# LayerNorm's vectors loaded as single rows and spread over the partitions by products with ones; two constant matrices made on the chip

## The chip, the cores and the metric
The kernel runs on all 8 cores of one Trainium2 chip. Its time is the device time of the slowest core in microseconds (us), as the median of several runs.

## The reference
One decoder layer on x of 1 x 512 x 2048, all in fp32. One projection gives queries, keys, values, an attention gate, the input and the gate of a recurrent branch, and two merge gates. Cut to what matters:

```python
attn = sliding_window_attention(q, k, v, sinks, rel_bias)
y_attn = (attn * jax.nn.silu(g_attn)) @ w_attn_out
h = rg_lru(causal_depthwise_conv(x_rnn, conv_w, conv_b), w_r, b_r, w_i, b_i, lru_lambda)
y_rnn = (h * jax.nn.silu(g_rnn)) @ w_rnn_out
mixed = jax.nn.sigmoid(m_attn) * y_attn + jax.nn.sigmoid(m_rnn) * y_rnn
out = mixed @ w_out
return layer_norm(DEEPNORM_ALPHA * x + out, ln_g, ln_b)
```

LayerNorm takes the mean and the variance of a token over its 2048 features, then multiplies by ln_g and adds ln_b, two vectors of 2048 numbers.

## The kernel before
Each core computes 64 tokens of the output (OWN = 64). The recurrence runs over all positions up to its own tokens, so each core also projects the recurrent branch for its whole history of 512 positions, tile by tile of 128 channels (t = 0 to 15), in three fp32r products of high and low parts (L903 to L905). Everything else is computed for its own 64 tokens alone, in fp32: the tokens are the stationary operand (128 x 64), a weight row block of 128 x 1024 is the moving one. Such a block is a unit of 512 KB. Its two halves of 512 columns go to the two halves of the array's columns, and so to PSUM partitions 0 to 63 and 64 to 127 (own_unit, L940). So partition p < 64 of a result holds token p's features of one half, partition p + 64 those of the other. There are 208 such units, for the groups q, ga, gr, ma, at, mr, rn and out; "at", "rn" and "out" are the output projections of attention, of the recurrence, and of the whole.

The order of the work is written out once, in STEPS: steps ("A", u) for the first two recurrent tiles while the tokens arrive, ("K", u) for keys and values, (t, 0) to (t, 3) for t from 2 to 15, and ("T", 0) to ("T", 7) for the tail. In (t, 0) and (t, 2) TensorE computes half of recurrent tile t each, in (t, 0) also the gates of tile t - 1; in (t, 1) and (t, 3) it works through five or six weight units. ScalarE, VectorE and TensorE all loop over STEPS, so each engine's program is in this order. ScalarE makes a weight's high part (wx_high, L436), VectorE its low part (wx_low, L614); ScalarE takes the sigmoids of the gates and three further functions per tile.

All weights come over one queue, SyncE's, in the order of STREAM (L371), into a ring of 16 slots of 512 KB, `raw`. From the end of tile 15's projection on, 16 more slots (`raw_more`, in the place of the tokens' parts `xt`) take units too. Before an issue SyncE waits until the item that had the slot before is used up (slot_free), which for most items is a count of TensorE's finished items.

What the change touches:
- `lasting_sb`, loaded once early (L366, ahead of the seventh pair of token tiles), holds three 128 x 128 constants, the channels' parameters and a mask. The constants are the identity, half of identity plus its roll by 64, and half of identity minus that roll. The last two are used in the last two matmuls (L1108, L1109), which combine the moments of a token's two halves. The identity is used in all transposes and in the residual (L930).
- `ln_gb` (128 x 2 x 1024) holds ln_g and ln_b as seen by each partition: the one half of the features on partitions 0 to 63, the other on 64 to 127. GpSimd issues four broadcasts from memory for it once the attention is finished (L398 to L402). VectorE reads it in the last four instructions (L882, L889), after a wait for all four (L880).
- `sig_mr` takes the sigmoids of the merge gate "mr" (L497), first in step (13, 1). It and `ln_gb` lie where the attention's tiles lay before.
- `misc`, two banks of PSUM, is used by the attention, then by the transposes of the recurrent gate (L1066, last in step (7, 3)), and from step (13, 3) by the group "rn". Between them it is free.

Of the kernel before, what the change touches and what calls it, by code (L numbers as in the profile page):

```python
# [12 lines left out]
P = 128  # L13
# [52 lines left out]
STEPS = [(c, u) for c in "AK" for u in range(XU)] + [(t, j) for t in range(2, KT) for j in range(4)] + [("T", i) for i in range(len(TAIL))]  # L66

ATT = 3

ITEMS, STREAM = [], []  # L70
# [91 lines left out]
def hybrid_layer(nc, x_units, kv_units, wx_units, own_units, gate_units, lasting, passing, one_hot,  # L162
                 ln, out):
    with ExitStack() as ctx:
# [47 lines left out]
        lasting_sb = sb("lasting_sb", [P, LASTING])  # L212
        ident = lasting_sb[:, 0:3 * P].rearrange("p (a n) -> p a n", a=3)
        chan_sb = lasting_sb[:, 3 * P:3 * P + 8 * KT].rearrange("p (t n) -> p t n", n=8)
# [23 lines left out]
        ln_gb = sb("ln_gb", [P, 2, 2, CHUNK])  # L238
        sig_mr = sb("sig_mr", [P, 2, CHUNK])

        q_tok = g_rnn[:, 0, :]
# [50 lines left out]
        mixed_turned, mixed_kept = sem("mixed_turned"), sem("mixed_kept")  # L292
        last_landed = sem("last_landed")
        x_scaled = sem("x_scaled")
        stats_ready, mom_ready = sem("stats_ready"), sem("mom_ready")
# [31 lines left out]
        @block.sync  # L327
        def _(sp_eng):
            def slot_free(s):

                before = BEFORE_IT[s]
                if before is None:
                    return
                kind, a, b = before
                if kind == "x":
                    sp_eng.wait_ge(x_lo_ready, x_number(UK * a + 1))
                elif kind == "wx":
                    sp_eng.wait_ge(wx_lo_ready, wx_number(a, b))
                elif kind == "kv":
                    sp_eng.wait_ge(items_done, DONE["keys", a, 0])  # L340
                else:
                    sp_eng.wait_ge(items_done, DONE[before])

            for s, item in enumerate(STREAM):
                kind, a, b = item
                if kind == "x":
                    src = x_units[a]
                elif kind == "kv":
                    src = kv_units[a]
                elif kind == "wx":  # L350
                    src = wx_units[2 * a + b]
                else:
                    src = own_units[OWN_UNITS.index(item)]
                if s == 0:

                    for piece in range(2):
                        cols = slice(S * piece, S * piece + S)
                        sp_eng.dma_start(raw_of(("x", 0, 0))[:, cols], x_units[0][:, cols]).then_inc(first_landed[piece], 16)
                        cols = slice(0, UK * P) if piece == 0 else slice(UK * P, UNIT)
                        for t in range(2):  # L360
                            sp_eng.dma_start(raw_of(("wx", t, 0))[:, cols], wx_units[2 * t][:, cols]
                                             ).then_inc(first_landed[2 + 2 * piece + t], 16)
                if s < 3:
                    continue
                if item == ("x", 6, 0):
                    sp_eng.dma_start(lasting_sb[:, :], lasting).then_inc(lasting_landed, 16)  # L366
                if item == ("kv", 1, 0):
                    sp_eng.dma_start(passing_sb[:, :], passing).then_inc(passing_landed, 16)
                    sp_eng.dma_start(one_hot_sb, one_hot).then_inc(passing_landed, 16)
                slot_free(s)  # L370
                sp_eng.dma_start(raw_of(item), src).then_inc(landed_sem(item), 16)  # L371
                if kind == "kv" and a in (0, XU // 2):
                    t = int(a > 0)
                    sp_eng.dma_start(gate_raw[:, t, :], gate_units[t]).then_inc(gate_landed[t], 16)
                if kind == "wx" and b == 1 and a >= 2:
                    sp_eng.wait_ge(gate_lo_ready, a - 1)
                    sp_eng.dma_start(gate_raw[:, a % 2, :], gate_units[a]).then_inc(gate_landed[a % 2], 16)
            for p in range(2):
                sp_eng.wait_ge(normed, p + 1)
                sp_eng.dma_start(out[:, p, :], z[:, p, :]).then_inc(stored, 16)  # L380
            sp_eng.wait_ge(stored, 32)

        @block.gpsimd
        def _(pool):
# [12 lines left out]

            pool.wait_ge(attn_saved, 2)  # L398
            for n in range(2):
                for half in range(2):  # L400
                    pool.dma_start(ln_gb[OWN * half:OWN * half + OWN, n, :, :].rearrange("p a n -> p (a n)"),
                                   ln[n, half].partition_broadcast(OWN)).then_inc(last_landed, 16)  # L402

        @block.scalar
        def _(act):
# [83 lines left out]
            def group_sigmoid(g):  # L489
# [5 lines left out]
                elif kind == "mr":  # L495
                    act.wait_ge(attn_saved, 2)
                    A(sig_mr[:, p, :], own_bank[:, bank, :], ACT.Sigmoid).then_inc(bank_read[bank], 1)  # L497
# [11 lines left out]
            for step in STEPS:  # L509
# [60 lines left out]
                elif j == 1:  # L570
                    gate_sigmoids(KT - 1)
                    decays(KT - 1)
                    norm_root(KT - 1)
                elif j in (4, 5):
                    act.wait_ge(mixed_turned, j - 3)
                    turned_to(mixed_t[:, 8 * (j - 4):8 * (j - 3), :], gate_bank[:, j - 4, :]).then_inc(mixed_kept, 1)
                if step == (ATT, 0):
                    act.wait_ge(q_turned, 1)
                    A(q_t[:, :, :].rearrange("p a n -> p (a n)"), misc[:, 0, :], ACT.Copy).then_inc(q_saved, 1)
# [5 lines left out]
        def _(dve):  # L585
# [167 lines left out]
            def merge(p):  # L753
# [5 lines left out]
                V.tensor_tensor(mixed[:, p, :], mixed[:, p, :], sig_ma[:, p, :], ALU.add).then_inc(mixed_ready, 1)  # L759

            def sum_stats(p):
                dve.wait_ge(items_done, DONE["own", ("out", p), KT - 1])
# [3 lines left out]
            for step in STEPS:  # L766
# [40 lines left out]
                elif j == 1 and c != "T":  # L807
# [9 lines left out]
                    if c == ATT + 2:  # L817
                        own_probs(0)
                elif j == 2 and c != "T":
                    if c + 1 < KT:  # L820
                        wx_low(c + 1, 0)
# [57 lines left out]
            V.scalar_tensor_tensor(spread[:, 3:4], spread[:, 1:2], LN_EPS, spread[:, 2:3], ALU.add, ALU.add).then_inc(var_ready, 1)  # L879
            dve.wait_ge(last_landed, 64)  # L880
            for p in range(2):
# [11 lines left out]
        def _(pe):  # L893
# [31 lines left out]
            def residual(p):  # L925


                for k in (HK * p, HK * p + 4, HK * p + 1, HK * p + 5, HK * p + 2, HK * p + 6, HK * p + 3, HK * p + 7):
                    n, b = k % HK // 4, k % 4
                    mm(own_bank[OWN * n:OWN * n + OWN, bank_turn(("out", p))[0], b * P:b * P + P], x_own[:, k, :], ident[:, 0, :],  # L930
                       start=(b == 0), stop=False)
# [24 lines left out]
            def turn_blocks(bank, src):  # L956
                for b in range(4):
                    ins = turn(bank[:, b * P:b * P + P], src[:, b * P:b * P + P], ident[:, 0, :])
                return ins

            def turn_keys():
# [3 lines left out]
                for g in range(2):  # L965
                    cols, at = slice(g * P, g * P + P), g * KEYS
                    turn(misc[:, 1, at:at + WINDOW], kv_prev[:, cols], ident[:, 0, :])
                    ins = turn(misc[:, 1, at + WINDOW:at + KEYS], kv_own[:, cols], ident[0:OWN, 0, 0:OWN])
                ins.then_inc(k_turned, 1)

            def score(rd):
# [9 lines left out]
                ins.then_inc(scores_done, 1)  # L981

            def turn_probs(rd):
                if rd == 0:
# [4 lines left out]
                for j in range(4):  # L989
                    turn(misc[:, 0, j * P:j * P + P], probs[:, 4 * rd + j, 0:WINDOW], ident[:, 0, :])  # L990
                    ins = turn(misc[0:OWN, 1, j * P:j * P + P], probs[:, 4 * rd + j, WINDOW:KEYS], ident[:, 0, :])
                ins.then_inc(turned, 1)
# [15 lines left out]
            for step in STEPS:  # L1008
# [40 lines left out]
                if step == (2, 1):  # L1049
                    turn_keys()  # L1050
                if step == (ATT - 1, 3):
                    pe.wait_ge(*read_of(("q", 0)))
# [19 lines left out]
                for g, k in (TAIL[j] if c == "T" else BATCH[step]):  # L1072
                    kind, p = g
                    if k == 0 and kind == "rn":
                        pe.wait_ge(gr_saved, 2)
                    elif k == 0:
# [23 lines left out]
                if step == ("T", 0):  # L1100
                    recurrent_gates(KT - 1)
                    pe.wait_ge(x_scaled, 1)
                    for p in range(2):
                        pe.wait_ge(*read_of(("mr", p)))
                        residual(p)

            pe.wait_ge(mom_ready, 1)
            mm(misc[:, 0, 0:2], ident[:, 1, :], moments[:, :], start=True, stop=True)  # L1108
            mm(misc[:, 0, 2:3], ident[:, 2, :], moments[:, 0:1], start=True, stop=True).then_inc(mom_shared, 1)  # L1109

# [6 lines left out]
def bucket_one_hot():  # L1117
# [16 lines left out]
    return rows  # L1134


def half_constants():

    import numpy as np

    same = np.eye(P, dtype=np.float32)
    other = np.roll(same, OWN, axis=0)
    return np.ascontiguousarray(np.stack([same, 0.5 * same + 0.5 * other, 0.5 * same - 0.5 * other], axis=1))

# [62 lines left out]
```

## Time and profile before

| | |
|---|---|
| three runs | 447.75, 448.99, 471.67 us; median 448.99 us |
| profiled execution, its own time | 448.3 us |
| its span (slowest core, first to last instruction) | 446.5 us |
| spans of the eight cores | 443.7 to 446.5 us |
| granted TensorE clock | 0.994 to 0.996 of full speed |
| busy, share of the span | TensorE 96%, weight loads 54%, VectorE 44%, ScalarE 47%, GpSimd 2% |
| moved | 139.73 MB at a mean of 313 GB/s |
| transfers | 208 units, 32 weight and 8 key transfers of up to 512 KB, 16 gate tiles of 128 KB, LayerNorm 4 x 256 KB, constants 260 KB |

The span is that of one core from its first to its last instruction; the execution's time holds 1.8 us more, before and after it. An fp32 matmul shows as two instructions on TensorE, each with a weight load. A matmul's duration holds its way through the array, so neighbours overlap and their sum is more than the time that passes; the chain of work gives the time that passes. In the chain, "x24" counts instructions and their weight loads: 6 units are 24. SPq is SyncE's queue, which only issues transfers.

### The profile page before, as it was taken

The numbers are of one execution on the slowest core, as the hardware profiler recorded it, in microseconds if no ns is written. First come the engines' busy times: TensorE is split into PE (matmuls) and PEld (weight loads), VectorE is DVE, ScalarE is ACT, GpSimd is POOL, SyncE is SP. The second block draws the span as 40 slices with busy tenths as digits, with TensorE's granted clock in tenths as the row PEclk, the third lists the DMA queues.
The fourth block names the chain that finished last, engine by engine and source line by source line (L and its number), as shares of the span: only waits on it lengthen the run. The fifth ranks groups of instructions, "written<-read, shape, count | busy, mean of one in ns | idle before, by whom it ended". The sixth has DMA issues, their size and how long they took to land.

```text
span 446.5 us, 5029 instructions; the slowest of 8 cores (443.7 to 446.5 us)
## 1 busy us (share of the span) xinstructions
PE 429.2 (96%) x1920; PEld 241.3 (54%) x1920; DVE 195.1 (44%) x300; ACT 210.9 (47%) x277; POOL 7.2 (2%) x17
## 2 busy tenths in 40 slices
PE   8899999999999999999999999999999999998983
PEld 4674546565555555565656555655555555643321
DVE  3656644546726351534444342625252525443003
ACT  4534159644655554635364544455455555671000
POOL 0000030000000001000000000000000000000000
PEclk9999999999999999999999999999999999999997
DMA  7999999999999999999999999999999999999991
GB/s 225 314 322 342 326 294 307 330 345 335 318 320 348 336 310 300 342 327 343 338 305 322 325 328 295 309 306 321 313 316 304 310 331 317 338 344 327 326 305 54
DMA packets 41043, 139.73 MB, mean 313 GB/s; under 512 B 4683, under 2 KB 7276, under 8 KB 41020
## 3 DMA queue, kind: packets, MB, share of 16 engines
q1 hardware_dynamic: 40220, 137.27, 94.6%
q0 software_dynamic: 800, 2.15, 1.9%
q8 instruction: 15, 0.25, 0.3%
q14 instruction: 8, 0.07, 0.0%
HBM read 138.56 MB, written 0.84 MB: 312 GB/s over the span
## 4 chain that ended last, share of the span: by engine, by line
PE 80%; DMA 12%; DVE 3%; ACT 2%; SPq 2%; issue 1%; DVEq 0%
PE own_bank L940 30%; PE xr_bank L903 13%; PE xr_bank L904 11%; PE xr_bank L905 11%; PE misc L940 5%; DMA raw<-kv_units 4%; DMA raw<-own_units 4%; DMA raw<-x_units 3%; PE gate_bank L951 2%; PE gate_bank L953 2%; PE gate_bank L952 2%; SPq L371 1%; PE own_bank L921 1%; PE misc L980 1%; DVE kv_lo L609 1%
## 5 line engine op out<-in xcount | busy, mean ns | idle before, releaser
L940 PE MATMUL own_bank<-raw,x_own 128*64 128x512 f32 x512 | 115.4, 596 | 0.0
L903 PE MATMUL xr_bank<-xt,wx_hi 128*128 128x512 f32 x240 | 97.6, 407 | 2.3 <-DVE xt L604 2.3
L904 PE MATMUL xr_bank<-xt,wx_hi 128*128 128x512 f32 x240 | 94.2, 392 | 0.0
L905 PE MATMUL xr_bank<-xt,wx_lo 128*128 128x512 f32 x240 | 93.8, 391 | 0.0
L940 PEld LDWEIGHTS own_bank<-raw,x_own 128*64 128x64 f32 x512 | 34.8, 137 | 67.0 <-issue 66.6
L903 PEld LDWEIGHTS xr_bank<-xt,wx_hi 128*128 128x128 f32 x240 | 45.2, 188 | 33.6 <-issue 21.3
L622 DVE SCALAR_TENSOR_TENSOR xc<-xr_bank,lasting_sb,xc 128x511 f32<-128x511 f32 (+2 forms) x48 | 35.9, 748 | 46.2 <-ACT xc L444 45.0
L614 DVE TENSOR_TENSOR wx_lo<-raw,wx_hi 128x1024 fp32r<-128x1024 f32 x29 | 35.4, 1222 | 46.0 <-ACT wx_hi L436 45.9
L905 PEld LDWEIGHTS xr_bank<-xt,wx_lo 128*128 128x128 f32 x240 | 45.2, 188 | 10.0
L904 PEld LDWEIGHTS xr_bank<-xt,wx_hi 128*128 128x128 f32 x240 | 45.3, 189 | 8.5
L463 ACT ACTIVATE rec<-gate_bank,lasting_sb 128x512 f32<-128x512 f32 x16 | 11.0, 688 | 81.2 <-PE gate_bank L953 81.2
L636 DVE TENSOR_TENSOR drive<-drive,xc 128x512 f32<-128x512 f32 x16 | 11.1, 693 | 72.3 <-ACT drive L464 72.3
L444 ACT ACTIVATE xc<-xr_bank,lasting_sb 128x512 f32<-128x512 f32 x16 | 12.4, 774 | 61.9 <-PE xr_bank L905 61.9
L436 ACT ACTIVATE wx_hi<-raw 128x1024 fp32r<-128x1024 f32 x29 | 30.2, 1043 | 1.8 <-DMA raw<-wx_units 1.8
L940 PE MATMUL misc<-raw,h_own 128*64 128x512 f32 x128 | 28.9, 596 | 1.8 <-DVE h_own L660 1.8
L463 ACT ACT_TABLE_LOAD x16 | 20.5, 1283 | 0.3
L472 ACT ACT_TABLE_LOAD x16 | 20.5, 1283 | 0.3
L480 ACT ACT_TABLE_LOAD x16 | 20.5, 1283 | 0.3
L653 DVE TENSOR_TENSOR_SCAN norm<-rec,drive 128x512 f32<-128x512 f32 x16 | 19.6, 1225 | 1.7
L940 PEld LDWEIGHTS misc<-raw,h_own 128*64 128x64 f32 x128 | 8.7, 137 | 18.8 <-issue 16.1
L428 ACT ACTIVATE kv_hi<-raw 128x1024 fp32r<-128x1024 f32 x8 | 8.4, 1055 | 19.0 <-DMA raw<-kv_units 13.9
L940 PE MATMUL own_bank<-raw,mixed_t 128*64 128x512 f32 x64 | 15.0, 598 | 2.2 <-DMA raw<-own_units 2.0
(148 smaller groups left out, 411.3 us busy)
## 6 DMA issues: line engine op xcount, KB each, us to landing
raw<-own_units SPq DMA_DIRECT2D x192, 512.0 KB, 13.1
raw<-wx_units SPq DMA_DIRECT2D x30, 512.0 KB, 12.6
raw_more<-own_units SPq DMA_DIRECT2D x16, 512.0 KB, 15.0
raw<-kv_units SPq DMA_DIRECT2D x8, 512.0 KB, 17.7
raw<-x_units SPq DMA_DIRECT2D x7, 512.0 KB, 13.8
gate_raw<-gate_units SPq DMA_DIRECT2D x16, 128.0 KB, 15.4
ln_gb<-ln POOLq DMA_DIRECT2D x4, 256.0 KB, 10.4
raw<-wx_units SPq DMA_DIRECT2D x2, 384.0 KB, 6.9
```

What stands on the lines that cost most here:

```text
L436: A(split_of(t)[0][:, h, :], raw_of(("wx", t, h)), ACT.Copy).then_inc(wx_hi_ready, 1)
L444: A(xc[:, t % 2, :], xr_bank[:, t % 2, :], ACT.Identity, scale=chan_sb[:, t, 3:4], bias=chan_sb[:, t, 4:5]).then_inc(conv_begun, 1)
L463: A(rec[:, t % NR, :], gate_bank[:, 0, :], ACT.Sigmoid, bias=chan_sb[:, t, 5:6]).then_inc(sig_r_ready, 1)
L472: A(decay_sq[:, :], rec[:, t % NR, :], ACT.Exp, scale=scales[:, 2, t:t + 1]).then_inc(decay_sq_ready, 1)
L480: A(norm[:, :], norm[:, :], ACT.Sqrt).then_inc(norm_ready, 1)
L614: V.tensor_tensor(lo[:, h, :], raw_of(("wx", t, h)), hi[:, h, :], ALU.subtract).then_inc(wx_lo_ready, 1)
L622: V.scalar_tensor_tensor(xc[:, t % 2, back:S], xr_bank[:, t % 2, 0:S - back], chan_sb[:, t, 3 - back:4 - back], xc[:, t % 2, back:S], ALU. ...
L653: V.tensor_tensor_scan(norm[:, :], rec[:, t % NR, :], drive[:, t % NR, :], 0.0, ALU.mult, ALU.add).then_inc(scan_done, 1)
L903: mm(bank, hi, xt[:, k, 0, :], start=(k == 0), stop=False)
L904: mm(bank, hi, xt[:, k, 1, :], start=False, stop=False)
L905: return mm(bank, lo, xt[:, k, 0, :], start=False, stop=(k == KT - 1))
L940: ins = mm(bank[rows], tokens[:, k, :], weights[:, CHUNK * n:CHUNK * n + CHUNK], start=(k == 0 and kind != "out"), stop=(k == last))
```

## The change
The four broadcasts of `ln` go. GpSimd fills a tile `ones` (128 x 64), then loads four rows of 4 KB: ln_g's two rows onto partitions 0 and 64 of `sig_mr`'s place, ln_b's onto the same partitions of the second half of `ln_gb`. In step (9, 1) TensorE spreads ln_g (spread_rows(0)), in step (9, 3) ln_b (spread_rows(1)): four matmuls each, with a row of ones as the stationary operand (1 x 64) and a row of 512 numbers as the moving one, from partition 0 or 64 to the lower or the upper half of the partitions of one of `misc`'s two banks. After each, ScalarE copies `misc` (128 x 1024) to its half of `ln_gb`, at the end of its steps (9, 2) and (9, 3). The first product of "rn" waits for the second copy, the first sigmoid of "mr" for the second spread. The host lays `ln` out as two times two rows.

Of the three constants only the identity is still loaded (`lasting_sb` from column 256 on, 132 KB). VectorE makes the other two from it in step (8, 2), ahead of the low part of the next weights, in five instructions and two waits for its own results (half_constants).

```diff
@@ sync
-                    sp_eng.dma_start(lasting_sb[:, :], lasting).then_inc(lasting_landed, 16)
+                    sp_eng.dma_start(lasting_sb[:, 2 * P:LASTING], lasting).then_inc(lasting_landed, 16)
@@ gpsimd
             pool.wait_ge(attn_saved, 2)
+            pool.memset(ones[:, :], 1.0).then_inc(ones_ready, 1)
             for n in range(2):
-                for half in range(2):
-                    pool.dma_start(ln_gb[OWN * half:OWN * half + OWN, n, :, :].rearrange("p a n -> p (a n)"),
-                                   ln[n, half].partition_broadcast(OWN)).then_inc(last_landed, 16)
+                for p in range(2):
+                    pool.dma_start(ln_rows[n][OWN * p:OWN * p + 1, :, :].rearrange("p a n -> p (a n)"), ln[n, p:p + 1, :]
+                                   ).then_inc(ln_landed, 16)
@@ scalar
                 elif kind == "mr":
-                    act.wait_ge(attn_saved, 2)
+                    act.wait_ge(ln_spread, 2)
...
+                if c == LN and j in (2, 3):
+                    act.wait_ge(ln_spread, j - 1)
+                    A(ln_gb[:, j - 2, :, :], misc[:, :, :], ACT.Copy).then_inc(ln_saved, 1)
@@ vector
+            def half_constants():
+                half, low, high = halves[:, 1, :], halves[:, 1, 0:OWN], halves[:, 1, OWN:P]
+                V.tensor_scalar(half, ident, 0.5, None, ALU.mult).then_inc(halves_ready, 1)
+                dve.wait_ge(halves_ready, 1)
+                V.tensor_tensor(halves[:, 0, 0:OWN], low, high, ALU.add)
+                V.tensor_tensor(halves[:, 0, OWN:P], low, high, ALU.add)
+                V.tensor_tensor(low, low, high, ALU.subtract).then_inc(halves_ready, 1)
+                dve.wait_ge(halves_ready, 2)
+                V.tensor_scalar(high, low, -1.0, None, ALU.mult).then_inc(halves_ready, 1)
...
                 elif j == 2 and c != "T":
+                    if c == KT // 2:
+                        half_constants()
...
-            dve.wait_ge(last_landed, 64)
+            dve.wait_ge(ln_saved, 2)
@@ tensor
+            def spread_rows(n):
+                if n == 0:
+                    pe.wait_ge(ones_ready, 1)
+                    pe.wait_ge(ln_landed, 64)
+                    pe.wait_ge(gr_saved, 2)
+                else:
+                    pe.wait_ge(ln_saved, 1)
+                for half in range(2):
+                    rows = slice(OWN * half, OWN * half + OWN)
+                    for p in range(2):
+                        row = slice(OWN * p, OWN * p + 1)
+                        ins = mm(misc[rows, p, :], ones[row, :], ln_rows[n][row, half, :], start=True, stop=True)
+                ins.then_inc(ln_spread, 1)
...
+                if step in ((LN, 1), (LN, 3)):
+                    spread_rows(j // 2)
...
                     if k == 0 and kind == "rn":
-                        pe.wait_ge(gr_saved, 2)
+                        pe.wait_ge(ln_saved, 2)
...
+            pe.wait_ge(halves_ready, 3)
             pe.wait_ge(mom_ready, 1)
-            mm(misc[:, 0, 0:2], ident[:, 1, :], moments[:, :], start=True, stop=True)
-            mm(misc[:, 0, 2:3], ident[:, 2, :], moments[:, 0:1], start=True, stop=True).then_inc(mom_shared, 1)
+            mm(misc[:, 0, 0:2], halves[:, 0, :], moments[:, :], start=True, stop=True)
+            mm(misc[:, 0, 2:3], halves[:, 1, :], moments[:, 0:1], start=True, stop=True).then_inc(mom_shared, 1)
```

Here LN = 9, and ln_rows is (sig_mr, ln_gb[:, 1, :, :]).

## Rows read from the trace of the kernel before

**Rows 1.** The page, parts 1 and 2: busy time, and DMA's busy tenths.
```profile
PE 429.2 (96%) x1920; PEld 241.3 (54%) x1920; DVE 195.1 (44%) x300; ACT 210.9 (47%) x277; POOL 7.2 (2%) x17
...
DMA  7999999999999999999999999999999999999991
```

**Rows 2.** Waits of TensorE: who waited for what, us in total, times, longest.
```profile
PE xr_bank L903 <- DVE xt L604: 2.3, 3, 1.3
PE own_bank L940 <- DMA raw<-own_units: 2.0, 4, 1.4
...
PE misc L940 <- DVE h_own L660: 1.8, 1, 1.8
```

**Rows 3.** The chain that ended last, pieces in order: start us, us, what.
```profile
27.04 20.06 DMA raw<-kv_units
...
53.26 1.14 DVE kv_lo L609
...
67.11 0.23 PE xr_bank L903
...
97.82 1.45 PE misc L980 x16
99.27 5.30 PE own_bank L940 x24
...
153.15 1.01 PE misc L1002 x8
...
418.37 19.32 DMA raw<-own_units
```

**Rows 4.** The cores: span and granted clock of two of the eight.
```profile
core 1: 446.5 us, clock 0.994
...
core 3: 443.7 us, clock 0.995
```

**Rows 5.** DMA issues: number, size of one, median us from issue to landing.
```profile
ln_gb<-ln POOLq DMA_DIRECT2D x4, 256.0 KB, 10.4
...
lasting_sb<-lasting SPq DMA_DIRECT2D x1, 260.0 KB, 15.6
```

**Rows 6.** Windows: stretch, length, busy time by engine, PEclk, DMA share, GB/s.
```profile
165.00:175.00 10.00, 10.00 (x50) 6.61 (x48) 3.60 (x7) 2.46 (x4) 2.08 (x4) 1.00 1.01 316
175.00:185.00 10.00, 10.00 (x48) 6.00 (x46) 3.12 (x4) 5.82 (x9) 0.00 (x0) 1.00 1.03 296
```

**Rows 7.** Line 371, issues of 332.5 and of 337.0 us; landing of the first.
```profile
L371 SPq DMA_DIRECT2D raw<-own_units x1: 328/328/328, 332.5 to 332.5; - x1
...
DMA to landing us min/median/max: 7.7/7.7/7.7
...
L371 SPq DMA_DIRECT2D raw<-own_units x1: 328/328/328, 337.0 to 337.0; - x1
```

**Rows 8.** The page, part 5, two groups: busy us, mean ns of one | idle before.
```profile
L940 PE MATMUL own_bank<-raw,x_own 128*64 128x512 f32 x512 | 115.4, 596 | 0.0
...
L905 PE MATMUL xr_bank<-xt,wx_lo 128*128 128x512 f32 x240 | 93.8, 391 | 0.0
```

**Rows 9.** Tile misc, the scores' weight loads: ns min/median/max, first and last start.
```profile
L980 PEld LDWEIGHTS misc<-k_t,q_t x32: 129/133/133, 97.7 to 105.5; 64*64 64x64 f32 x32
```

**Rows 10.** Groups by shape on ScalarE and VectorE: busy us, mean ns.
```profile
L541 ACT ACTIVATE kv_prev<-misc 128x512 f32<-128x512 f32 x1 | 0.6, 597 | 4.8 <-PE own_bank L921 4.8
...
L603 DVE COPY x_own<-raw 128x128 f32<-128x128 f32 x7 | 1.6, 227 | 4.8 <-ACT xt L419 4.7
```

**Rows 11.** Timeline of ScalarE and VectorE: start us, us, instruction [idle before, what ended it].
```profile
226.79 1.23 DVE L614 TENSOR_TENSOR wx_lo<-raw,wx_hi 128x1024 fp32r<-128x1024 f32 x1 [3.47 <-ACT wx_hi L436]
...
247.71 1.04 ACT L436 ACTIVATE wx_hi<-raw 128x1024 fp32r<-128x1024 f32 x1
254.28 0.78 ACT L444 ACTIVATE xc<-xr_bank,lasting_sb 128x512 f32<-128x512 f32 x1 [5.54 <-PE xr_bank L905]
...
260.99 1.22 DVE L614 TENSOR_TENSOR wx_lo<-raw,wx_hi 128x1024 fp32r<-128x1024 f32 x1
```

More of the change, by code:

```diff
@@ L68 @@
 ATT = 3
+LN = 9
 ITEMS, STREAM = [], []
@@ L212, in hybrid_layer @@
         lasting_sb = sb("lasting_sb", [P, LASTING])
-        ident = lasting_sb[:, 0:3 * P].rearrange("p (a n) -> p a n", a=3)
+        halves = lasting_sb[:, 0:2 * P].rearrange("p (a n) -> p a n", a=2)
+        ident = lasting_sb[:, 2 * P:3 * P]
         chan_sb = lasting_sb[:, 3 * P:3 * P + 8 * KT].rearrange("p (t n) -> p t n", n=8)
@@ L239, in hybrid_layer @@
         sig_mr = sb("sig_mr", [P, 2, CHUNK])
+        ones = sb("ones", [P, OWN])
+        ln_rows = sig_mr, ln_gb[:, 1, :, :]
         q_tok = g_rnn[:, 0, :]
@@ L292, in hybrid_layer @@
         mixed_turned, mixed_kept = sem("mixed_turned"), sem("mixed_kept")
-        last_landed = sem("last_landed")
-        x_scaled = sem("x_scaled")
+        ones_ready, ln_landed, ln_spread, ln_saved = sem("ones_ready"), sem("ln_landed"), sem("ln_spread"), sem("ln_saved")
+        x_scaled, halves_ready = sem("x_scaled"), sem("halves_ready")
         stats_ready, mom_ready = sem("stats_ready"), sem("mom_ready")
@@ L929, in residual @@
                     n, b = k % HK // 4, k % 4
-                    mm(own_bank[OWN * n:OWN * n + OWN, bank_turn(("out", p))[0], b * P:b * P + P], x_own[:, k, :], ident[:, 0, :],
+                    mm(own_bank[OWN * n:OWN * n + OWN, bank_turn(("out", p))[0], b * P:b * P + P], x_own[:, k, :], ident,
                        start=(b == 0), stop=False)
@@ L957, in turn_blocks @@
                 for b in range(4):
-                    ins = turn(bank[:, b * P:b * P + P], src[:, b * P:b * P + P], ident[:, 0, :])
+                    ins = turn(bank[:, b * P:b * P + P], src[:, b * P:b * P + P], ident)
                 return ins
@@ L966, in turn_keys @@
                     cols, at = slice(g * P, g * P + P), g * KEYS
-                    turn(misc[:, 1, at:at + WINDOW], kv_prev[:, cols], ident[:, 0, :])
-                    ins = turn(misc[:, 1, at + WINDOW:at + KEYS], kv_own[:, cols], ident[0:OWN, 0, 0:OWN])
+                    turn(misc[:, 1, at:at + WINDOW], kv_prev[:, cols], ident)
+                    ins = turn(misc[:, 1, at + WINDOW:at + KEYS], kv_own[:, cols], ident[0:OWN, 0:OWN])
                 ins.then_inc(k_turned, 1)
@@ L989, in turn_probs @@
                 for j in range(4):
-                    turn(misc[:, 0, j * P:j * P + P], probs[:, 4 * rd + j, 0:WINDOW], ident[:, 0, :])
-                    ins = turn(misc[0:OWN, 1, j * P:j * P + P], probs[:, 4 * rd + j, WINDOW:KEYS], ident[:, 0, :])
+                    turn(misc[:, 0, j * P:j * P + P], probs[:, 4 * rd + j, 0:WINDOW], ident)
+                    ins = turn(misc[0:OWN, 1, j * P:j * P + P], probs[:, 4 * rd + j, WINDOW:KEYS], ident)
                 ins.then_inc(turned, 1)
@@ L1134, in bucket_one_hot @@
     return rows
[L1137 to L1143, printed above, removed]
 def kernel(x, w_in, conv_w, conv_b, w_r, b_r, w_i, b_i, lru_lambda, sinks, w_attn_out, w_rnn_out, w_out,
@@ L1182 @@
     sinks_o = np.repeat(np.asarray(sinks)[0][heads[0] + heads[1]].reshape(2, PAIRS), OWN, axis=0)
-    ln = c(np.stack([np.asarray(ln_g)[0], np.asarray(ln_b)[0]]).reshape(2, 2, 2, CHUNK).transpose(0, 2, 1, 3).reshape(2, 2, D // 2))
+    ln = c(np.stack([np.asarray(ln_g)[0], np.asarray(ln_b)[0]]).reshape(2, 2, D // 2))
     shared = {"kv_units": kv_units, "wx_units": wx_units, "own_units": own_units, "gate_units": gate_units}
@@ L1193 @@
         keep = (np.arange(CORES) > CORES - 1 - core).astype(np.float32)
-        lasting = np.concatenate([half_constants().reshape(P, -1), chan.reshape(P, -1), np.tile(keep, (P, 1))], axis=1)
+        lasting = np.concatenate([np.eye(P, dtype=np.float32), chan.reshape(P, -1), np.tile(keep, (P, 1))], axis=1)
         passing = np.concatenate([np.tile(key_valid, (P, 1)), sinks_o, table], axis=1)
```

## Prediction
> **What bounds the kernel now.** I read the page from the top, then the cores, then the matmul engine's waits, then the chain. The page [rows 1] shows two resources that are full at once: TensorE is busy for 429.2 us, 96% of the span, and the digits of the DMA engines stand at 9 in every slice but the first and the last. Busy shares don't say which of the two is worth something, so the waits have to. In all, TensorE waits 2.3 us for the first tokens' low parts, 1.8 us for the last scan and 2.0 us, in four pieces, for weights of the output projection [rows 2]. Between these it never waits for a transfer. The chain [rows 3] says the same in order of time: until 54.4 us it runs through transfers (the one issued at 27.04 us lands 20.06 us later, and ScalarE and VectorE turn it into the keys' parts, the last in 1.14 us from 53.26), then through TensorE with hardly a break, and at 418.37 us it jumps to the last weight unit, 19.32 us in flight, which lands at 418.37 + 19.32 = 437.7 us. So there are three stretches: start, bound by DMA; middle, bound by TensorE, with transfers queued behind each other and no one waiting for them; tail, bound by both to within 2.0 us. Core 1 is the slowest with 446.5 us; the others are up to 2.8 us shorter [rows 4] and have the same shape.
>
> **Removed: bytes.** The two LayerNorm vectors were loaded as four broadcasts of 256 KB [rows 5]; now four rows of 4 KB are loaded. That is 4 x 252 x 1024 B = 1.03 MB less. At the 316 and 296 GB/s of the two stretches that hold these loads [rows 6] it is 3.3 to 3.5 us of this core's DMA time; I take 3.3. The constants' load of 260 KB [rows 5] loses 128 x 256 x 4 B = 131 KB. At the same rates, this is 0.4 us. It stands ahead of the key units whose landing the chain follows, so these 0.4 us come off the start and off everything behind it: -0.4. (If VectorE's softplus work, which stands between that landing and the keys' part, were released by something else, it would be 0.)
>
> The 3.3 us are not on the path where they are saved: TensorE waits for no transfer between 54 and 418 us. What they can do is bring the later transfers forward. Slots of the ring are freed by TensorE, so the time of each issue follows TensorE, and the saving lives only as long as transfers are queued. The thinnest place that I found is at 337.0 us: the unit issued at 332.5 lands 7.7 us later, at 340.2, and the next is issued at 337.0 [rows 7]. The queue there is worth 3.2 us. It would be 3.3 + 0.4 us shorter, and TensorE's additions (below) make the issue later still, so the DMA engines run dry there for a moment. From then on transfers stand no more than 3.2 us better relative to TensorE than before. The tail needs 2.0 us for its stalls to go [rows 2], so 3.2 are enough: -2.0.
>
> **Added on TensorE: eight products.** spread_rows(0) stands ahead of the weights of step (9, 1), spread_rows(1) ahead of those of step (9, 3). Each has four matmuls, one row of ones (64 columns) by one row of 512, onto a quarter: array rows from 0 or 64, columns 0 to 63 or 64 to 127. One row in costs what 128 cost, if the time goes by the 512 columns streamed; nothing in the trace speaks against this. Price of one: a weight unit of the middle stretch has two such matmuls of 512 columns in fp32, one on each half of the columns, each issued as two instructions, and six units take 5.30 us in the chain [rows 3], 0.88 us a unit. The instructions of such units last 596 ns where the fp32r ones of the same 512 columns last 391 ns [rows 8], and those follow each other every 0.23 us in the chain [rows 3]. So an fp32 instruction holds its part of the array for about 0.23 + 0.20 = 0.43 us, a matmul for 0.86 us, and the unit's 0.88 us show that its two halves run at once.
>
> For quarters there are two rows. The scores (64*64 tiles, row group and column group both change) have eight matmuls of 192 columns in 1.45 us; at 0.86 x 192/512 = 0.32 us each, that is four pairs (1.29 us) and 0.16 us for changing the array's division. The second half of the value products is two 64*64 tiles on the same rows and different columns; all four matmuls of 256 columns take 1.01 us [rows 3], again two pairs of 0.43 us and 0.15 us. No row has two matmuls on the same columns and different rows, or four quarters at work. That gives the bounds of one spread_rows: four at once, 0.88 + 0.15 = 1.0 us; two at once, 1.9 us; one after the other, 4 x 0.86 + 0.15 = 3.6 us. There is one more limit: eight weight loads of 133 ns [rows 9], if they follow one another, fill 1.06 us. I take 1.1 us each, 2.2 us for both, because in both rows whatever stood on separate parts of the array overlapped; the ends, 2.0 and 7.2 us, stay for the range. This lies wholly on the path: +2.2.
>
> Row and rule: six units in 5.30 us are matmuls on the same 128 rows and different columns, and they overlap. The Trainium skill, in "TensorE: Matmul & The Clock Gate", Part 3 (Packing small matmuls), says that a weight load overlaps running matmuls only when its row group differs. Taken strictly, the second column half of spread_rows would wait for the first, which would give the two-at-once price, 1.9 us each. The 0.88 us of a unit disagree, so I let the row decide, and keep this as a rival. The Trainium skill, in "TensorEngine Tiling (Array Packing)", Key Properties, says that the four 64x64 tiles work independently and that changing the division drains the array; by it a spread would cost 1.0 us, and the 0.15 us left over in both rows agree with a drain of that size.
>
> **Added elsewhere.** ScalarE copies 128x1024 from PSUM twice. Half of that from PSUM takes 597 ns [rows 10], twice that is 1.2 us; the same size from SBUF takes 1.04 us [rows 11]. So 1.0 to 1.2 us each. The first follows the high part of the weights, which ends at 247.71 + 1.04 = 248.75 us; ScalarE then has 5.5 us free before 254.28 [rows 11]; TensorE wants it at 254.2 us, ahead of the second spread, so 4.2 us are left over. The second follows the high part of the convolved input; behind it is the next weights' high part, whose low part VectorE makes at 260.99 us only [rows 11]: hidden, and 1.1 us at the most on TensorE if not. VectorE's half_constants is five small instructions. A copy of 128x128 takes 227 ns [rows 10]; five of these, though three are on half as many elements, are 1.1 us, and they fit in the 3.5 us that VectorE is idle ahead of 226.79 [rows 11]: 0. GpSimd's fill of ones and its four smaller issues are on an engine that has nothing else to do, 60 us ahead of their use: 0. The new waits (sigmoid of the merge gate on ln_spread, first rnn product on ln_saved, the last pair of matmuls on halves_ready) are for things done tens of microseconds before: 0. SyncE issues as many transfers as before. Nothing at the end changes: the LayerNorm chain has the same instructions.
>
> **Sum.** 446.5 - 0.4 + 2.2 - 2.0 = 446.3 us of span. The profiled execution took 448.3 us, 1.8 more than its span; so 448.1 us. Its 448.3 lies between the two lower of the three times shown (447.75 and 448.99, the median), so I make no correction: 448.1 us. Each core's sum has the same form; a core at 443.7 us with smaller stalls comes to about 445, so core 1's like remains slowest.
>
> **Rivals.**
> *Quarters in pairs* (two tiles on the same columns, or two on the same rows, exclude each other): 3.8 instead of 2.2 us, 449.7 us. For it: no row shows more than two at once. Against: both kinds of pair that are shown overlap fully.
> *Quarters one after another*, the case that ends slower: the place is the two spreads, the price 7.2 us, less 0.4 and 2.0: +4.8 us, 453.1 us. It is slower than before from the point where a spread costs more than 1.2 us. Against it: the same two rows.
> *The tail keeps its stall*: the transfers end as late, relative to TensorE, as before, since a queue that runs dry at 337 us restarts slowly. Then the 2.0 us are not won: 448.3 - 0.4 + 2.2 = 450.1 us. It decides once the gain in the tail is under 2.0 of the possible 3.2 us.
> *DMA is the real bound* and TensorE's additions hide in its shadow: the end moves by all that was saved, 3.3 + 0.4: 444.6 us. Against: only 2.0 us of TensorE's time is spent waiting for weights.
>
> **Chances.** Forecast 0.60, pairs 0.17, one after another 0.07, stall kept 0.10, DMA bound 0.06. The range runs from 446.5 (the forecast with the lower bound of the spreads and half of the DMA case's gain) to 451.0 (pairs with part of the stall, and the second copy not hidden); only the serial case and a part of the DMA case lie outside. All cases are within 9 us of the present time, and 2% (about what a measurement of this kernel can tell from no change) is 9 us. So: faster 0.02, same 0.95, slower 0.03, the last two small ones for what I haven't seen.
>
> **What would show it.** Step "bytes": total bytes 1.16 MB lower; the landings between 172 and 188 us closer together. Step "start": the keys' matmul at 54.0 instead of 54.4 us. Step "spreads": misc<-ones in the chain, with 1.1 us for eight instructions; 1.9 or 3.6 tell the rivals. Step "tail": TensorE's wait for own_units gone, and the last transfer landing more than 2 us ahead of its matmul. Step "copies and constants": no new wait of TensorE near 230 to 270 us. Wrong it would be if TensorE got a new wait there, or if transfers near 337 us starved enough to stall it.

## The result and the profile after

| | before | changed |
|---|---|---|
| median of 23 runs | 470.97 us | 450.53 us |
| lowest | 447.75 us | 448.89 us |
| ratio of the two (below) | 1 | 1.0039 (95%: 1.0025 to 1.0053) |
| profiled execution, its span | 448.3 us, 446.5 us | 450.6 us, 448.8 us |
| mean of the eight cores' spans | 444.6 us | 446.5 us |
| bytes | 139.73 MB | 138.56 MB |

The two medians can't be compared: in 12 of the 23 runs before and in 7 of the 23 after, some cores had a lower granted clock than the others and the time was 20 us longer or more, so every ratio here leaves such runs out, and a mean over runs of the eight cores' spans also leaves out those with a core under 0.98. The ratio is a loss of 1.75 us (1.1 to 2.4), within 2%, but clear of noise. The forecast was 0.2 us faster than the execution profiled before, so the sign is wrong.

The page of the changed kernel, parts 1 and 2:

```profile
PE 431.5 (96%) x1936; PEld 242.4 (54%) x1936; DVE 195.9 (44%) x305; ACT 212.9 (47%) x279; POOL 7.2 (2%) x18
...
DMA  7999999999999999999999999999999999999981
...
DMA packets 40851, 138.56 MB, mean 309 GB/s; under 512 B 4747, under 2 KB 7468, under 8 KB 40828
```

TensorE has 16 more instructions and is busy 2.3 us longer than in [rows 1]; 1.17 MB less are moved, but all DMA digits but one are the same. The waits of TensorE, and two cores, as in [rows 2, 4]:

```profile
PE own_bank L964 <- DMA raw<-own_units: 2.6, 7, 0.9
...
PE misc L964 <- DVE h_own L671: 1.8, 1, 1.8
PE xr_bank L927 <- DVE xt L615: 1.1, 1, 1.1
```

```profile
core 1: 448.8 us, clock 0.994
...
core 3: 446.4 us, clock 0.994
```

The wait for the weights of the output projection, which was to go, is still there: 2.6 us where [rows 2] had 2.0. Over the eight cores it was 0.7 to 2.0 us before (mean 1.3) and is 0.4 to 2.6 us now (mean 1.1). The chain of the changed kernel:

```profile
242.64 1.02 PE misc L1019 x8
243.66 5.30 PE own_bank L964 x24
...
254.62 1.02 PE misc L1019 x8
255.64 5.30 PE own_bank L964 x24
...
421.10 18.86 DMA raw<-own_units
```

A set of four products takes 1.02 us and stands ahead of its units, whose own 5.30 us are as in [rows 3]. The last transfer is issued at 421.10 instead of 418.37 us and is in flight as long as before, 18.86 against 19.32 us. TensorE is later, and the transfers are later with it. The tile `ones` in the first set, forms and durations (LDWEIGHTS is a weight load):

```profile
L1019 PEld LDWEIGHTS misc<-sig_mr,ones x8: 127/130/131, 242.6 to 242.6; 1*64 1x64 f32 x8
L1019 PE MATMUL misc<-sig_mr,ones x8: 587/613/638, 242.6 to 243.1; 1*64 1x512 f32 x8
```

An instruction with one row in lasts 613 ns, as one with 128 rows does (596 ns, [rows 8]), and eight of them, four matmuls, pass in 1.02 us. At the prediction's 0.86 us for one matmul, that is four at once and 0.16 us more.

The added work of the other engines, timeline of VectorE and of ScalarE:

```profile
222.64 0.22 DVE L775 TENSOR_SCALAR lasting_sb<-lasting_sb 128x128 f32<-128x128 f32 x1
...
223.42 0.20 DVE L781 TENSOR_SCALAR lasting_sb<-lasting_sb 128x64 f32<-128x64 f32 x1
226.19 1.23 DVE L625 TENSOR_TENSOR wx_lo<-raw,wx_hi 128x1024 fp32r<-128x1024 f32 x1 [2.57 <-ACT wx_hi L444]
```

```profile
248.05 1.00 ACT L587 ACTIVATE ln_gb<-misc 128x1024 f32<-128x1024 f32 x1
254.66 0.78 ACT L452 ACTIVATE xc<-xr_bank,lasting_sb 128x512 f32<-128x512 f32 x1 [5.61 <-PE xr_bank L929]
...
258.36 1.00 ACT L587 ACTIVATE ln_gb<-misc 128x1024 f32<-128x1024 f32 x1
```

The constants are done by 223.62 us, and VectorE then still waits 2.57 us for the next weights. The first copy ends 5.6 us ahead of ScalarE's next work. Both lie in gaps, as forecast, and between 225 and 275 us TensorE has the same one wait (0.8 us, for ScalarE) before and after. The two windows that held the broadcasts, as in [rows 6]:

```profile
165.00:175.00 10.00, 10.00 (x48) 6.52 (x46) 3.23 (x6) 2.48 (x4) 2.05 (x5) 1.00 1.00 322
175.00:185.00 10.00, 10.00 (x48) 6.13 (x46) 3.49 (x5) 5.80 (x9) 0.00 (x0) 1.00 0.99 329
```

As much as before is moved there, or a little more, now with weights in the place of the broadcasts: the transfers do come forward. The question is where that went before the tail.

### The profile page after: what moved, and what is told of

It is laid out like the page before. It is cut to its first block, busy times and chain, and to the rows that moved or that the text cites. A ratio compares the mean times of both kernels' runs of the same rounds, so it can differ in the third digit from the quotient of the medians.

```text
span 448.8 us, 5071 instructions; the slowest of 8 cores (444.7 to 448.8 us)
## 1 busy us (share of the span) xinstructions
PE 431.5 (96%) x1936; PEld 242.4 (54%) x1936; DVE 195.9 (44%) x305; ACT 212.9 (47%) x279; POOL 7.2 (2%) x18
## 2 busy tenths in 40 slices
DMA packets 40851, 138.56 MB, mean 309 GB/s; under 512 B 4747, under 2 KB 7468, under 8 KB 40828
## 4 chain that ended last, share of the span: by engine, by line
PE 88%; DMA 6%; ACT 2%; DVE 2%; issue 1%; SPq 1%; DVEq 0%; ACTq 0%
PE own_bank L964 31%; PE xr_bank L927 14%; PE xr_bank L928 13%; PE xr_bank L929 13%; PE misc L964 5%; DMA raw<-own_units 4%; DMA raw<-x_units 2%; PE own_bank L945 2%; PE gate_bank L975 2%; PE gate_bank L977 2%; PE gate_bank L976 2%; PE misc L936 1%; PE misc L938 1%; PE misc L937 1%; PE misc L1004 1%
## 5 line engine op out<-in xcount | busy, mean ns | idle before, releaser
L647 DVE TENSOR_TENSOR drive<-drive,xc 128x512 f32<-128x512 f32 x16 | 11.1, 693 | 73.2 <-ACT drive L472 73.2
L964 PEld LDWEIGHTS misc<-raw,h_own 128*64 128x64 f32 x128 | 8.7, 137 | 18.8 <-issue 16.1
L964 PE MATMUL own_bank<-raw,mixed_t 128*64 128x512 f32 x64 | 15.4, 600 | 2.6 <-DMA raw<-own_units 2.6
```

Source lines behind the costliest of these rows:

```text
L964: ins = mm(bank[rows], tokens[:, k, :], weights[:, CHUNK * n:CHUNK * n + CHUNK], start=(k == 0 and kind != "out"), stop=(k == last))
```

## The experiments

Two theories. *Work conserved*, that of the prediction: transfers queue up from start to end, so what is saved at one place brings the transfers of the tail forward, by no more than is queued at the queue's thinnest place. *The queue forgets*: between the early surplus and the tail, each issue waits for TensorE to free a slot, and the queue runs down to a floor in any case; at the start of the tail, transfers stand as they always do relative to TensorE. Each experiment is compared with the kernel before, measured beside it.

**e1_constants: the constants alone.** The early load and half_constants as in the change, the broadcasts as before.

```diff
-                    sp_eng.dma_start(lasting_sb[:, :], lasting).then_inc(lasting_landed, 16)
+                    sp_eng.dma_start(lasting_sb[:, 2 * P:LASTING], lasting).then_inc(lasting_landed, 16)
...
+                    if c == KT // 2:
+                        half_constants()
```

> Only the constants' part of the change: 131 KB less in the early load, two constant matrices made by VectorE in step (8, 2), the LayerNorm broadcasts as before. Both theories below say the same: the start gains 0.3 to 0.5 us and nothing is added, so 0.4 us less than before (448.1 against 448.5 for the undisturbed runs of before). If VectorE's five instructions delayed something, there would be a new wait of TensorE near 225 to 235 us.

Measured: ratio 1.0002 (0.9987 to 1.0017), so 0.1 us slower, with 0.4 us faster inside the interval. The cores' mean span is 444.0 us, 0.6 less than in the profiled execution of before; but over all runs side by side it is 444.0 against 444.1 us, a difference of 0.1 (up to 0.4 by its interval). The part costs nothing, and little or nothing of the 0.4 us is gained.

**e2_bytes: the LayerNorm bytes alone.**

```diff
+            pool.memset(ln_gb[:, :, :, :], 1.0).then_inc(filled, 1)
+            pool.wait_ge(filled, 1)
             for n in range(2):
                 for half in range(2):
-                    pool.dma_start(ln_gb[OWN * half:OWN * half + OWN, n, :, :].rearrange("p a n -> p (a n)"),
-                                   ln[n, half].partition_broadcast(OWN)).then_inc(last_landed, 16)
+                    pool.dma_start(ln_gb[OWN * half:OWN * half + 1, n, :, :].rearrange("p a n -> p (a n)"),
+                                   ln[n, half:half + 1, :]).then_inc(last_landed, 16)
```

> Only the LayerNorm bytes: the four broadcasts become four rows of 4 KB onto partitions 0 and 64, the rest of the tile is filled with ones by GpSimd, and nothing is spread. So the scaling by ln_g and ln_b is left out for 126 of the 128 partitions; TensorE and ScalarE do exactly what they did before. Theory 'work conserved' (the prediction's): the 3.3 us of transfers saved at 170 us bring the tail's transfers forward and its stall of 1 to 2 us goes: 1 to 2.5 us faster. Theory 'the queue forgets': between 170 and 380 us issues are paced by TensorE and the queue drains to its floor in either kernel, so at 380 us the landings stand as before: within 0.5 us of before, tail stall kept at 1 to 2 us.

Measured: ratio 1.0003 (0.9987 to 1.0019). A gain of 0.6 us or more is outside the interval: 1.03 MB less, and no time. The wait of its slowest core for weights is still there:

```profile
PE own_bank L942 <- DMA raw<-own_units: 1.4, 4, 0.8
```

**e3_twice: the broadcasts issued twice.**

```diff
             pool.wait_ge(attn_saved, 2)
+            for n in range(2):
+                for half in range(2):
+                    pool.dma_start(ln_gb[OWN * half:OWN * half + OWN, n, :, :].rearrange("p a n -> p (a n)"),
+                                   ln[n, half].partition_broadcast(OWN)).then_inc(last_landed, 16)
+            pool.wait_ge(last_landed, 64)
...
-            dve.wait_ge(last_landed, 64)
+            dve.wait_ge(last_landed, 128)
```

> The LayerNorm broadcasts of before are issued a second time behind the first, at about 185 us: 1.05 MB more, some 3.4 us of transfer time. 'Work conserved': all of it arrives in the tail, 3 us slower (451.5). 'The queue forgets': landings late by 3 us near 200 us, by nothing at 300 us, and the time within 0.5 us of before.

Measured: ratio 1.0035 (1.0019 to 1.0052), 1.6 us slower. Neither number: work conserved said 3, forgetting said under 0.5. The eight cores' mean span is only 0.4 us longer (interval 0.1 to 0.7), so most of the 1.6 us is that the cores lie further apart and the slowest counts: their waits for weights are 0.2 to 3.7 us in the profiled execution, 0.7 to 2.0 in that of before.

**e4_late: the same broadcasts in the tail.**

```diff
             pool.wait_ge(attn_saved, 2)
+            pool.wait_ge(items_done, DONE["rec", KT - 1, 1])
```

> The same four broadcasts as before, but issued by GpSimd when the last recurrent tile's projection is done (about 380 us) instead of at 169 us. Same bytes in all. 'Work conserved': no change, within 0.5 us, since the queue never runs dry either way. 'The queue forgets': the 3.3 us were free at 169 us and are paid in full in the tail, 2.5 to 3.5 us slower (451 to 452).

Measured: ratio 1.0102 (1.0084 to 1.0120), 4.6 us slower with not one byte more. GpSimd issues them from 386 us on. Work conserved falls with this and with e2_bytes. The slowest core's wait, 3.4 us instead of 0.7 to 2.0:

```profile
PE own_bank L941 <- DMA raw<-own_units: 3.4, 8, 1.5
```

Over the cores it is 3.3 us in the mean, 2.0 more than before. The eight cores' mean span is 3.8 us longer (3.5 to 4.1). The rest, 1.8 us beyond what these waits show, stays open.

**f3_at_298: the same broadcasts at 298 us.**

```diff
             pool.wait_ge(attn_saved, 2)
+            pool.wait_ge(items_done, DONE["rec", 11, 1])
```

> The four broadcasts of before issued at about 298 us instead of 169. 'The queue forgets': saved or added transfers of 3.3 to 3.5 us fade at about 3 us in 100, and 80 us are left up to the tail: landings late by 3 us at 310 us, by about 1 at 377 us, and the time 0.5 to 1.5 us above before. 'Work conserved': no change.

Measured: ratio 1.0028 (0.9993 to 1.0064), 1.3 us slower, unclear by itself, between 169 us (nothing) and the tail (4.6 us). The eight cores' mean span is 1.4 us longer (0.9 to 2.0).

How the queue moves in these kernels: us from issue to landing of a weight transfer on SyncE's queue, mean of eight cores, for one and the same issue, counted in SyncE's order (in brackets, the mean time of that issue in the kernel before). Each column is one profiled execution. For f3_at_298 the six cores with a granted clock above 0.99 give the same to 0.1 us.

| issue | before | changed | e1_constants | e2_bytes | e3_twice | e4_late | f3_at_298 |
|---|---|---|---|---|---|---|---|
| 102 (149.5 us) | 13.9 | 14.3 | 13.2 | 13.2 | 13.7 | 13.0 | 13.7 |
| 120 (180.2 us) | 15.3 | 11.1 | 13.9 | 9.9 | 18.8 | 9.2 | 9.9 |
| 162 (246.6 us) | 12.3 | 9.5 | 10.9 | 9.3 | 15.4 | 9.0 | 9.6 |
| 187 (290.1 us) | 5.6 | 5.5 | 5.1 | 4.8 | 9.1 | 4.9 | 4.9 |
| 243 (377.2 us) | 7.7 | 7.6 | 7.2 | 7.3 | 8.2 | 6.7 | 10.0 |
| 256 (388.6 us) | 16.7 | 16.7 | 16.4 | 16.0 | 16.9 | 20.6 | 19.0 |

The same in the profile's own lines, on core 1: weights issued from 186 to 216 us and, behind the dots, from 286 to 336 us. First before, then e2_bytes, then e3_twice.

```profile
DMA to landing us min/median/max: 10.4/12.8/15.2
...
DMA to landing us min/median/max: 5.6/8.0/10.1
```

```profile
DMA to landing us min/median/max: 6.0/9.9/11.8
...
DMA to landing us min/median/max: 5.2/8.3/11.5
```

```profile
DMA to landing us min/median/max: 15.3/17.1/19.3
...
DMA to landing us min/median/max: 9.3/12.3/14.3
```

Without the broadcasts the transfers are 4 to 6 us quicker to land at 180 us, some 3 us at 247 us, and under 1 us at 290 us. Executions differ by up to 1.3 us before the broadcasts are even issued (first row); between e1_constants and e2_bytes, which start alike at 13.2 us, the saving is 4.0, 1.6 and 0.3 us. It shrinks not because it is handed on, but because the kernel before has by then run down its queue as well, from 15.3 to 5.6 us. Below 4.8 us in the mean none of these kernels gets at issue 187, whatever it has saved. That is a floor: e2_bytes has 2.5 earlier units in flight at that issue and before has 3.5, so it isn't an empty queue. What sets it was not measured.

Two more readings carry this. The issues don't move: e2_bytes makes issues 120, 162, 187 and 243 at 180.2, 246.6, 290.0 and 377.2 us, within 0.1 us of before, so a transfer that lands sooner doesn't let the next one start sooner. And the rate gives way. Core 0, windows as in [rows 6], before and then e2_bytes:

```profile
190.00:225.00 35.00, 35.00 (x157) 20.40 (x156) 13.14 (x19) 16.95 (x23) 0.00 (x0) 1.00 1.00 337
225.00:300.00 75.00, 74.17 (x324) 43.07 (x322) 30.19 (x43) 35.14 (x44) 0.00 (x0) 1.00 0.99 320
300.00:377.00 77.00, 77.00 (x337) 43.55 (x337) 33.41 (x49) 40.72 (x51) 0.00 (x0) 1.00 0.99 316
```

```profile
190.00:225.00 35.00, 35.00 (x156) 20.39 (x156) 12.40 (x19) 17.70 (x23) 0.00 (x0) 1.00 0.97 316
225.00:300.00 75.00, 74.17 (x325) 42.78 (x325) 30.19 (x43) 34.98 (x45) 0.00 (x0) 1.00 0.97 309
300.00:377.00 77.00, 77.00 (x338) 43.79 (x335) 33.71 (x49) 40.16 (x51) 0.00 (x0) 1.00 0.98 316
```

In the mean of eight cores it is 335, 321 and 316 GB/s before and 316, 311 and 316 in e2_bytes. Between 190 and 300 us before moves 1.4 MB more, which is its backlog being worked off; from 300 us on both move what TensorE uses up. So DMA engines that are busy for 0.97 to 1.00 of the time moved anything from 309 to 337 GB/s: a 9 in the digits is not a full queue.

The other way round, an addition at 185 us stays for longer (3.5 us more at 290 us), since it puts off the moment at which the queue is down to its floor, and has faded to 0.5 us at 377 us; an addition at 298 us is still 2.3 us at 377 us. The queue forgets at the speed at which its transfers outrun TensorE, here some 3 us in 90 us, and what is left when the tail begins is paid.

**f1_products: the products alone**, with the broadcasts as before and no copies.

```diff
+                if step in ((9, 1), (9, 3)):
+                    spread_rows(j // 2)
```

> The kernel before with the eight products of the change added at the same two places, from the broadcast tile's own rows, their results unused: no transfer is saved, nothing is copied. The trace of the changed kernel has 1.02 us for each set of four. 'The queue forgets': transfers follow TensorE through the middle, so the products shift everything by 2.0 us and the tail's stall stays: 2.0 us slower, about 449.5. 'The stall absorbs it': a later TensorE meets transfers that have landed meanwhile, and 1 to 1.3 us of the tail's mean stall go: 0.7 to 1 us slower.

Measured: ratio 1.0050 (1.0011 to 1.0090), 2.2 us slower. Its chain on core 0 (granted clock 0.995):

```profile
242.76 1.02 PE misc L995 x8
...
254.75 1.02 PE misc L995 x8
```

2.04 us of products and 2.2 us of time: they are paid in full. The interval is wide, and its lower end, 0.5 us, alone wouldn't exclude the rival. The eight cores' mean span does: it is 1.9 us longer (1.6 to 2.2).

**f4_one_row_group: all rows from partition 0.**

```diff
-                        row = slice(OWN * p, OWN * p + 1)
+                        row = slice(0, 0 + 1)
```

> As f1_products, but all four matmuls of a set take their rows from partition 0, so they stand on the same array rows, two on each half of the columns, instead of on the four quarters. If the quarters are what makes four run at once, a set takes 1.9 us instead of 1.02, and the kernel is 1.8 us slower than f1_products. If anything up to four overlapped by itself, it stays 1.0 us.

Measured in one profiled execution (451.2 us), from the chain:

```profile
244.14 1.87 PE misc L995 x8
...
256.98 1.87 PE misc L995 x8
```

1.87 us instead of 1.02: on the same rows two run at once (two times 0.86 us and 0.15), on the four quarters four. Its time, from a single run, is not used.

**f2_in_tail and g1_in_tail: the changed kernel with its products in the tail**, where TensorE waits anyway; the rows of ln_g land in `ln_gb` too.

```diff
-                if step in ((LN, 1), (LN, 3)):
-                    spread_rows(j // 2)
+                if step in (("T", 2), ("T", 6)):
+                    spread_rows(j // 6)
...
-                        ins = mm(misc[rows, p, :], ones[row, :], ln_rows[n][row, half, :], start=True, stop=True)
+                        ins = mm(xr_bank[rows, p, :], ones[row, :], ln_rows[n][row, half, :], start=True, stop=True)
...
-                if c == LN and j in (2, 3):
-                    act.wait_ge(ln_spread, j - 1)
-                    A(ln_gb[:, j - 2, :, :], misc[:, :, :], ACT.Copy).then_inc(ln_saved, 1)
+                if c == "T" and j in (2, 6):
+                    act.wait_ge(ln_spread, 1 + j // 6)
+                    A(ln_gb[:, j // 6, :, :], xr_bank[:, :, :], ACT.Copy).then_inc(ln_saved, 1)
```

> The changed kernel with the two spreads moved to where TensorE waits anyway: the first to the head of tail step 2, ahead of its 1.8 us wait for the last scan, the second to the head of tail step 6, ahead of its waits for weights; they go to the recurrent tile's banks, free by then. Both theories: the first product set costs nothing; the second costs 1.0 us less what it takes from the tail's stall (1.3 us in the mean over cores), so between -0.3 and +0.4 us against before and 1.5 to 2 us faster than the changed kernel. If a copy of ScalarE in the tail delayed the critical functions, 1 us more.

Measured: ratio 0.9967 (0.9928 to 1.0006).

> f2_in_tail once more, beside the changed kernel on the same chip, since its interval was wide. In its profile the wait for the last scan was 0.7 us instead of 1.8 and the wait for weights 0.1 us in the mean over cores instead of 1.3, so both products hide. Expected: between -0.7 and +0.2 us against before. If the gain of the early load is real (0.3 us in the mean span of e1_constants), it is below before.

Measured: ratio 0.9986 (0.9959 to 1.0014). TensorE's waits on core 1:

```profile
PE misc L964 <- DVE h_own L671: 0.7, 1, 0.7
...
PE own_bank L964 <- DMA raw<-own_units: 0.2, 1, 0.2
```

The wait for the scan has shrunk from 1.8 to 0.7 us and that for weights from a mean of 1.3 to one of 0.2 us. The same eight products are now free. By neither run is the kernel faster than before: the mean span differs from that of before by 0.1 us either way (-0.1 in f2_in_tail, +0.1 in g1_in_tail, each within 0.3).

**g2_changed: the changed kernel again, beside g1_in_tail.**

> The changed kernel itself. 'The queue forgets' (two sets of 1.02 us, nothing given back): 1.5 to 2.0 us slower than before, ratio 1.0035 to 1.0045, and 1.5 to 2.5 us slower than g1_in_tail. If the place of the products made no difference, the two would be equal.

Measured: ratio 1.0037 (1.0012 to 1.0062), 1.7 us slower, as in the first comparison, and 2.3 us slower than g1_in_tail by the two ratios. The mean span is 1.9 us longer than before (1.7 to 2.2). Its mean wait for weights is 1.3 us, that of the kernel before.

## Why the prediction was wrong

- **Which resource bounds which stretch**: right for the time: up to the tail TensorE sets it, which is why 2.04 us of products cost 2 us. Not right was that transfers queue up through the whole middle: from 290 us on the queue is at its floor.
- **Bytes removed, 3.3 us of transfers at 170 us**: right in kind, low as a size. The landings at issue 120 come 4.2 us sooner relative to their issue, in e2_bytes 5.4, of which 0.7 was there before the broadcasts, and 4.0 between e1_constants and e2_bytes.
- **"From then on transfers stand no more than 3.2 us better relative to TensorE than before ... so 3.2 are enough: -2.0"**: this is the step that failed. The 3.2 us between the issue at 337.0 and the landing before it at 340.2 [rows 7] were read as queued work that a saving at 170 us would still meet and use up. But at this place the queue is at its floor in every kernel. The changed kernel, issues at 333.8 and 338.4 us:

```profile
L378 SPq DMA_DIRECT2D raw<-own_units x1: 327/327/327, 333.8 to 333.8; - x1
...
DMA to landing us min/median/max: 8.6/8.6/8.6
...
L378 SPq DMA_DIRECT2D raw<-own_units x1: 328/328/328, 338.4 to 338.4; - x1
```

  The unit of 333.8 lands at 342.4, 4.0 us behind the next issue, with 1.16 MB saved and TensorE later. Nothing of the saving was left to be handed on, so the gain of the tail's stall was 0.2 us in the mean (none in g2_changed) instead of 2.0. The rival "the tail keeps its stall" happened, with its time: 450.1 us, and the mean of 447.75, 448.3 and 448.99 us by 1.0039 is 450.1 as well. It had been given a chance of 0.10. Its reason, a queue that restarts slowly after running dry, was wrong: between 150 and 390 us each core of before and of the changed kernel has at least one transfer in flight at every moment, nearly always two or more. That its time fits to 0.1 us is luck in part: it holds 0.4 us for the start that the runs don't show, and 2.2 us for products that take 2.04.
- **Products, 2.2 us with four quarters at once**: right, 2.04 measured, 1.02 a set. The value taken from the eight weight loads one after another (1.1) was too high: the eight loads start within 0.1 us of each other, and the lower bound (1.0) held. The Trainium skill, "TensorEngine Tiling (Array Packing)", Key Properties, says that tiles work independently of each other, which agrees with the 1.02 us; the 1.0 us that the prediction drew from it was the better value. The Trainium skill, "TensorE: Matmul & The Clock Gate", Part 3, says that a weight load overlaps running matmuls only when its row group differs; taken strictly, that fits neither the 1.02 us nor f4_one_row_group, whose four matmuls stand on the same rows and still overlap in pairs (1.87 us for four of 0.86).
- **Start, -0.4 us**: not seen: 0.1 us slower with 0.7 either way in e1_constants, and by the mean span 0.1 us faster (0.4 faster to 0.2 slower).
- **Copies and constants, 0**: right, both in gaps, no new wait of TensorE.
- **Sum**: 2.04 for the products, less 0.2 for the stall, make 1.8 us. Measured were 1.75 us (1.1 to 2.4) and 1.9 us between the mean spans of the profiled executions.
- **Range**: the 450.1 us lie in it, but by luck: its upper part was there for products that run in pairs, which they don't. Its lower end, by the working that the prediction gives for it (448.1 - 0.2 - half of 3.5), would be 446.2, not 446.5 us.

## What to carry to other kernels

Bytes have the price of the stretch they are moved in. In a ring whose slots the compute engine frees, a saving upstream is worth nothing once the queue has reached its floor before the next place that waits for it. Look for that with the time from issue to landing along the kernel: where its low values stop falling, nothing saved earlier is left. Busy digits of the DMA engines don't show it, the rate in GB/s does. Added work on the bounding engine is paid in full in the middle and is free ahead of its waits: the same eight products cost 2 us in steps (9, 1) and (9, 3) and nothing in the tail.

## What was not expected of the hardware

At issue 187, where the queue is at its lowest, the time from issue to landing was 4.8 us in the mean in e2_bytes, with its own unit and 2.5 more in flight, and 5.6 us before, with 3.5 more; so a distance between issues and landings is not all work that a saving can take away. And 1.05 MB through GpSimd's queue, issued among the tail's weights, made the cores' mean span 3.8 us longer and the kernel 4.6 us, somewhat more than the 3.3 to 3.5 us that its bytes take at the rates of [rows 6].
